# Four weight subtractions of one mixer given from VectorE to GpSimd

**Trace summary.** One profiled execution on the slowest core, in us unless ns is written; L12 is line 12 of the kernel. 1 busy time (PEld: TensorE's weight loads), 2 busy tenths in 40 slices (PEclk: granted clock), 3 DMA queues, 4 the chain that ended last, 5 costly groups with the idle time before them and its releaser, 6 DMA issues.

```text
span 2014.0 us, 31272 instructions
## 1 busy us (share of the span) xinstructions
PE 1888.0 (94%) x12063; PEld 1580.7 (78%) x12063; DVE 1164.8 (58%) x1806; ACT 931.9 (46%) x1424; POOL 176.3 (9%) x185
## 2 busy tenths in 40 slices
PE   5999998999998999999998879989998999799997
PEld 2875565788887888888774579989988888699996
DVE  3426566433346555523535446677744578789987
ACT  3327555333324333311436645455533656387682
POOL 4010001000001222210010000013300000000000
PEclk9999999999999999999998989989999999899999
DMA  9225578333332223232340037645557442444443
GB/s 301 96 78 168 190 231 262 92 97 94 89 118 71 96 92 104 86 113 94 104 147 0 1 88 178 193 137 187 182 180 228 138 120 97 147 147 147 136 139 103
DMA packets 262823, 265.36 MB, mean 132 GB/s; under 512 B 6310, under 2 KB 230928, under 8 KB 262720
## 3 DMA queue, kind: packets, MB, share of 16 engines
q1 hardware_dynamic: 257856, 249.32, 39.9%
q0 software_dynamic: 4416, 13.49, 2.2%
q10 hardware_dynamic: 448, 1.12, 0.2%
HBM read 262.81 MB, written 1.10 MB: 131 GB/s over the span
## 4 chain that ended last, share of the span: by engine, by line
PE 78%; DVE 12%; ACT 5%; DMA 3%; issue 2%; SPq 0%; POOL 0%; DVEq 0%; ACTq 0%
PE bank L478 21%; PE bank L480 21%; PE bank L479 21%; PE bank L691 4%; DVE weights_fine L1794 2%; PE bank L708 2%; PE bank L472 2%; PE bank L536 2%; PE bank L525 2%; DMA region<-in_w_mod 2%; PE bank L698 1%; ACT weights_coarse L1119 1%; DVE region L2411 1%; DVE small L2095 1%; DMA region<-in_w_in_ab 1%
## 5 line engine op out<-in xcount | busy, mean ns | idle before, releaser
L1794 DVE TENSOR_TENSOR weights_fine<-region,weights_coarse 128x2048 fp32r<-128x2048 f32 (+3 forms) x187 | 431.4, 2307 | 383.7 <-ACT weights_coarse L1119 382.6
L1119 ACT CAST weights_coarse<-region 128x2048 fp32r<-128x2048 f32 (+3 forms) x187 | 358.7, 1918 | 353.6 <-PE bank L480 332.0
L478 PE MATMUL bank<-normed_coarse,weights_coarse 128*128 128x256 f32 (+1 forms) x1104 | 371.9, 337 | 9.2 <-DVE normed_fine L1907 4.1
L479 PE MATMUL bank<-normed_fine,weights_coarse 128*128 128x256 f32 (+1 forms) x1104 | 371.1, 336 | 0.0
L480 PE MATMUL bank<-normed_coarse,weights_fine 128*128 128x256 f32 (+1 forms) x1104 | 370.9, 336 | 0.0
L478 PEld LDWEIGHTS bank<-normed_coarse,weights_coarse 128*128 128x128 f32 x1104 | 212.1, 192 | 30.6 <-issue 9.9
L479 PEld LDWEIGHTS bank<-normed_fine,weights_coarse 128*128 128x128 f32 x1104 | 212.3, 192 | 20.9
L480 PEld LDWEIGHTS bank<-normed_coarse,weights_fine 128*128 128x128 f32 x1104 | 212.0, 192 | 20.9
L478 PE MATMUL bank<-x_turned_coarse,weights_coarse 128*128 128x256 f32 x616 | 179.2, 291 | 12.2 <-DVE x_turned_fine L1801 5.7
L479 PE MATMUL bank<-x_turned_fine,weights_coarse 128*128 128x256 f32 x616 | 176.8, 287 | 0.0
L480 PE MATMUL bank<-x_turned_coarse,weights_fine 128*128 128x256 f32 x616 | 176.7, 287 | 0.0
(11 more groups left out here) (283 smaller groups left out, 3544.1 us busy)
## 6 DMA issues: line engine op xcount, KB each, us to landing
region<-in_w_mod SPq DMA_DIRECT2D x48, 1024.0 KB, 5.3
region<-in_w_up SPq DMA_DIRECT2D x44, 1024.0 KB, 5.1
region<-in_w_in_c SPq DMA_DIRECT2D x30, 1024.0 KB, 5.1
region<-in_w_in_ab SPq DMA_DIRECT2D x20, 1024.0 KB, 5.3
region<-in_w_in SPq DMA_DIRECT2D x32, 512.0 KB, 4.7
region<-in_w_down SPq DMA_DIRECT2D x16, 1024.0 KB, 5.0
region<-in_w_in SPq DMA_DIRECT2D x14, 1024.0 KB, 5.1
region<-in_w_in SPq DMA_DIRECT2D x16, 384.0 KB, 3.5
```

The source lines that it names most:

```text
L478: nc.tensor.matmul(o, sc, mc, start=first, stop=False)
L479: nc.tensor.matmul(o, sc, mf, start=False, stop=False)
L1119: nc.scalar.copy(w_co[:, p, 0:size], raw_w[:, s, 0:size]).then_inc(coarse_ready, 1)
L1794: nc.vector.tensor_tensor(w_fi[:, p, 0:size], raw_w[:, s, 0:size], w_co[:, p, 0:size].bitcast(F32), ALU.subtract).then_inc(fine_ready, 1)
```

**Timings so far.**

| | before |
|---|---|
| time, median of 3 runs | 2015.29 us (2014.53 to 2021.33) |
| profiled execution | 2016.16 us, span 2014.0 us |
| TensorE matmul busy | 1888.0 us (94%) |
| VectorE busy | 1164.8 us (58%) |
| GpSimd busy | 176.3 us (9%) |
| fine parts on VectorE (L1794) | 187, 431.4 us |
| stretch of the scans, 1646 to 1700 us | TensorE 48.15, VectorE 45.15, ScalarE 34.55, GpSimd 0.00 of 54.00 us |

**Reference program.**

```python
def _mixer_ab(h, w_in, gate_up, gate_bias, norm_gain, w_out, rel_bias):
    proj = jnp.einsum('bsd,df->bsf', h, w_in).astype(jnp.float32)
    qa, ka, va, qb, kb, vb, lr_f, lr_b, gate = _split(
...
    oa = dilated_attention(heads(qa, A_HEADS), heads(ka, A_HEADS), heads(va, A_HEADS), rel_bias)
...
    ob = bidirectional_gated_scan(qh, kh, heads(g_f, B_HEADS), kh, heads(g_b, B_HEADS), heads(vb, B_HEADS))
    ob = _head_rmsnorm(ob, norm_gain)
    y = jnp.concatenate([oa, ob], axis=-1) * jax.nn.silu(gate)
    return jnp.einsum('bsf,fd->bsd', y.astype(h.dtype), w_out)
```

**Modification.** Four calls of `chunk()` become `chunk_elsewhere()`: the two before the loop over the scans and the two in its first group. VectorE only notes which slot and buffer they use. GpSimd makes those four fine parts, each in four subtractions of 128 x 512, when the coarse part and the fine part before are done. The last of the four waits for the first three and tells TensorE. VectorE's next own fine part waits for the last of GpSimd's.

```diff
+            def fine_elsewhere(size):
+
+                pool_fines.append((slots[0] % RING, coarse.n % PAIRS, size, coarse.n + 1))
+                slots[0] += 1
+                given[0] = coarse.next()
+
             def fine(size):
 
+                if given[0]:
+                    dve.wait_ge(fine_ready, given[0])
+                    given[0] = 0
...
+            def chunk_elsewhere():
+
+                fine_elsewhere(CHUNK8)
+                skip(2)
...
             step(nc.vector.memset(sT[:, 0, :, :], 0.0))
-            chunk()
+            chunk_elsewhere()
             ab_factors(0, 0)
-            chunk()
+            chunk_elsewhere()
...
                 if grp == 0:
-                    chunk()
+                    chunk_elsewhere()
...
+            def weight_fine():
+
+                s, p, size, n = next(given)
+                pool.wait_ge(coarse_ready, n)
+                pool.wait_ge(fine_ready, n - 1)
+                quarter = size // 4
+                for j in range(4):
+                    at = slice(j * quarter, (j + 1) * quarter)
+                    if j == 3:
+                        pool.wait_ge(pool_piece, pieces[0])
+                    m = nc.gpsimd.tensor_tensor(w_fi[:, p, at], raw_w[:, s, at], w_co[:, p, at].bitcast(F32), ALU.subtract)
+                    if j < 3:
+                        m.then_inc(pool_piece, 1)
+                        pieces[0] += 1
+                    else:
+                        m.then_inc(fine_ready, 1)
...
             norm_rows(0)
+            for _ in range(4):
+                weight_fine()
             pool.wait_ge(x_done, updates + 4)
             norm_rows(1)
```

More of the change, by code:

```diff
@@ L388, in two_block_kernel @@
         sums_ready, o_coarse, o_ready = sem("sums_ready"), sem("o_coarse"), sem("o_ready")
-        out_saved = sem("out_saved")
+        out_saved, pool_piece = sem("out_saved"), sem("pool_piece")
         def kview(w):
@@ L399, in two_block_kernel @@
         slot_release = []
+        pool_fines = []
         o_rows = []
@@ L1787, in copy_out @@
                 read(nc.vector.tensor_copy(dst, ps[0:m, 0:n]), b)
+            given = [0]
+            def fine_elsewhere(size):
+                pool_fines.append((slots[0] % RING, coarse.n % PAIRS, size, coarse.n + 1))
+                slots[0] += 1
+                given[0] = coarse.next()
             def fine(size):
+                if given[0]:
+                    dve.wait_ge(fine_ready, given[0])
+                    given[0] = 0
                 s, p = slots[0] % RING, coarse.n % PAIRS
@@ L2666, in _ @@
             assert loads[0] == OTHER_LOADS, loads
+            given = iter(pool_fines)
+            pieces = [0]
+            def weight_fine():
[13 more added lines that the diff above has]
+                        m.then_inc(fine_ready, 1)
             def even_fine(l):
```

**After the run.** The kernel needs nearly the same time, 0.34% more.

The changed kernel took 2024.27 us (median of 19 runs, 2021.30 to 2028.44) against 2016.49 us of the kernel before in the same runs: ratio 1.0034, 95% interval 1.0025 to 1.0043, a loss of 5 to 9 us.

What follows compares the result with a forecast made beforehand. TensorE bounds the kernel, but in this mixer's scans waits for VectorE and ScalarE in turn. Undisturbed, 1 us gain to 1 us loss; with exclusion, about 4 us loss: 2019 us predicted, range 2013 to 2026.

Steps and rivals of the forecast that it cites:

- its sum: Scans: GpSimd fine parts take 7 to 9 us, or VectorE's operations wait; 2 us each at second and third, about 4 us loss.
- the 9 us: Scans: four subtractions of about 2.25 us leave VectorE, 9.0 us in all, but not 9 us of gain.
- undisturbed bounds: Scans, neither engine disturbed: first fine part 1.4 us sooner, third 1.3 us later; between 1 us gain and 1 us loss.
- The step that was mis-sized: From a feed-forward GpSimd cast ending after 2.45 us: GpSimd and VectorE seem to exclude each other on SBUF operands.
- both victims: Scans: either GpSimd's fine part takes 7 to 9 us, or VectorE's running sums and factors wait a quarter of 1.27 us each.
- the forecast's 4 us: Scans: loss from TensorE waiting 2 us each for the second and third fine parts.
- The first fine part: Start of the scans: on GpSimd, undisturbed, it comes at 1651.5 us instead of 1652.88, 1.4 us sooner.
- The strongest way to a slower kernel: Scans: both engines block each other at all 16 quarters, 20 us less 9.0 saved, some TensorE time at lower clock: 2028 us.

**Why the prediction was right, and where its sum was off.**

The change gave four weight subtractions, among the scans of one mixer, from VectorE to GpSimd, in quarters of 128x512. The forecast was 2019 us, within half a per cent, with a range of 2013 to 2026; the time was 2024.27 us, ratio 1.0034 (1.0025 to 1.0043).

**The main cause.** A GpSimd subtraction and a VectorE operation with two SBUF operands held each other up, and with the change VectorE's running sums and decay factors are the chain through the scans. The stretch of the scans, from the coarse part of the first given chunk to the first reciprocal of the norm, took 59.25 us in place of 52.53. VectorE was busy for 51.54 us of it, and for 34.97 us when the four fine parts were left out and nothing ran beside it: 16.6 us of being held, to be rid of 8.6 us of subtractions (43.61 less 34.97). Of the 7.9 us between, 1.2 came out of VectorE's idle time (8.92 us before, 7.71 with the change), and 6.7 us made the stretch longer. The cause is shown by two runs of the whole kernel before with GpSimd at work on scratch, about equally long and at the same places: subtractions (23.0 us in all) took the stretch from 52.53 to 62.28 us and the time to 1.0067 of before, memsets (21.1 us) left them at 52.55 us and 1.0000.

**Where the 9 us went.** The forecast said that 9.0 us off VectorE are not 9 us of gain, since TensorE needs the fine part itself and GpSimd is slower at it. That held. Left out altogether, the four fine parts shorten the stretch by 6.15 us (52.53 to 46.38). With GpSimd writing zeros for 5.5 us in place of each fine part, which holds up only small copies, 5.54 us of that are lost again (to 51.92). The real subtractions add 7.33 us of exclusion (to 59.25). The sum is 6.72 us of loss. With zeros in their place the stretch came out 0.61 us shorter than before, inside the forecast's undisturbed bounds of 1 us either way, but not for the forecast's reasons alone: TensorE waited 0.67 us longer there (6.52 against 5.85 us), and its products took 1.28 us less (45.40 against 46.68 us) at a granted clock of 1.00 in place of 0.97, which the forecast did not count. The whole time of that run, 1.0000 to 1.0034 of before, is too uncertain to confirm the 0.61 us.

**The step that was mis-sized.** From a GpSimd cast that ended only with the VectorE fine part beside it, after 2.45 us, the forecast read that the two exclude each other. That was right, and it named both victims. But its sum took GpSimd as the one that loses: 7 to 9 us for a fine part, and 2 us of wait each for the second and third, 4 us in all. GpSimd needed 7.21, 6.46, 5.58 and 5.50 us where four undisturbed quarters take 5.1, so it lost 0.4 to 2.1 us at each. VectorE lost more, some 4 us at each: the two engines took turns, operation by operation, and VectorE's are the shorter ones, so that each waited for a quarter and a 0.69 us operation took 1.60 to 1.76 us. The sum also counted two of TensorE's waits where four grew. At the second fine part it was 2.11 us, and none before. At the third it was 2.13 us, for VectorE's factors and then not for the fine part, against 1.36 before. The sum put nothing on the first, which went from 2.80 to 3.60 us, nor on the fourth, where TensorE waited 1.93 us for VectorE's factors and not at all before. Together these are 5.6 us more; TensorE's products took 1.08 us longer besides (47.76 against 46.68 us, at a granted clock of 0.94 against 0.97). So the forecast's 4 us were 2.9 us at the two waits that it counted, and the loss was 6.72. That the time lay in the range does not bear the 4 us out: the range allowed any loss up to some 10 us.

**The first fine part** was to come 1.4 us sooner. It came 9.25 us after the start of its coarse part (1650.85 to 1660.10), against 8.46 before (1644.47 to 1652.93): 0.8 us later, as its four quarters took turns with the first running sum and the three operations behind it.

**The strongest way to a slower kernel**, all 16 quarters holding VectorE, 20 us less 9.0 us saved, nearly happened on VectorE: 16.6 us held, less 8.6 us saved. It is nearer to what the runs show than the sum that the forecast used. It cost less because each of the 16 quarters held VectorE for 1.04 us on average and not 1.27, and because 1.2 us of it lay in time that VectorE had idled. Before the decay factors of the second scan, for one, it waited 3.48 us for ScalarE in the kernel before, and 1.27 us with the change.

**What the Trainium skill says.** The Trainium skill, "SBUF — State Buffer", section "SBUF: two separate sides", states that VectorE and GpSimd share a pair of SBUF ports under an exclusive lock, which an operation holds to its end, and that a VectorE operation with two SBUF inputs takes part in this only against a GpSimd operation that reads SBUF. The runs agree on both: the stretch took 62.28 us beside subtractions, which read, and 52.55 us beside memsets, which only write. By this rule it was to be expected that the two exclude each other here; how much of it lay on the chain was only in the trace.

**What to carry to other kernels.**

Before work is given from VectorE to GpSimd to relieve VectorE, look at what VectorE does meanwhile: if those are operations with two SBUF operands and GpSimd's work reads SBUF too, the two took turns here, and VectorE was held for 4.1 us for each fine part that cost it 2.2 us itself. GpSimd's memsets were free beside the same operations; its subtractions might have been where VectorE is idle or off the chain, which no run here tried. A fine part in VectorE's program order, behind the factors that TensorE needs first, was also a priority: moved to another engine, it ran in the middle of them.

**What the runs showed of the hardware that was not expected.**

The turns are fair by operation, not by time: a VectorE addition of 128x4, 0.16 us long, lasted 1.22 us because it too waited for one quarter, while GpSimd's quarters averaged 1.546 us against 1.269 us for the same shape elsewhere in the kernel. Memsets on GpSimd held up something as well, VectorE's 128x4 copies (0.16 us became up to 0.61 us), but not the operations with two operands. From the run with zeros in place of the fine parts:

```profile
1660.96 0.61 DVE L2375 COPY region<-region 128x4 f32<-128x4 f32 x1
```

And TensorE's waits showed in its clock: after 3.60 us of wait the granted clock was 0.50, the lower level of 1.2 GHz, in the window from 1660.5 to 1665.3 us, and products of 128x256 lasted 0.41 us in place of 0.28; in the kernel before it was 0.50 from 1654.6 to 1657.4 us, after a wait of 2.80 us. In the kernel before this lay on the chain, which ran through TensorE there; with the change it lay beside the chain, which ran through VectorE. The stretch's mean granted clock was 0.97 before, 0.94 with the change, 0.89 with subtractions beside it, and 1.00 both with zeros in place of the four fine parts and with none of them.
